# Key latents and queries in one block of all stages: three query blocks multiplied between the last turns of the key latents

## The chip, the cores and the metric

The program runs on the 8 cores of one Trainium2 chip, each with its own slice of the tokens; no core sends anything to another. The metric is the device time of the slowest core in microseconds (us). On each core TensorE (PE) multiplies, ScalarE (ACT), VectorE (DVE) and GpSimd (POOL) work on tiles in SBUF and PSUM, and SyncE (SP) issues the transfers.

## What is computed

Two layers of a streaming encoder over 1024 tokens of width 2048, in float32. Cut to what this case touches, the first layer is:

```python
h = rmsnorm(x, norm_g)
proj = h @ w_in
c_q, c_kv, k_r, gate = jnp.split(proj, [512, 1024, 1088], axis=-1)
q  = (rmsnorm(c_q,  q_norm_g)  @ w_uq ).reshape(B, S, 16, 128 + 64)
kv = (rmsnorm(c_kv, kv_norm_g) @ w_ukv).reshape(B, S, 16, 128 + 128)
k_r = rope(rmsnorm(k_r, kr_g), cos, sin)          # one rotary key, shared by all heads
o = chunk_causal_attention(q_cat, k_cat, v, 192 ** -0.5)
x = x + (o * silu(gate)) @ w_o
```

The second layer (shared keys and values, sliding-window attention with sinks, a gate, and an output product) follows it.

## The kernel before

Every core computes the key latents (c_kv and k_r) of all 1024 tokens, and queries, gate and the rest for its own 128 tokens and 64 before them (LIVE = 192). Each float32 operand is split into a rounded part (hi, made by ACT) and a rest (lo, made by DVE), and a product takes two or three passes of PE over these parts.

Four classes make four stages: KeyLatents, Queries, LatentAttention and SecondLayer. Each has a function per engine (sync, gpsimd, tensor, scalar, vector), and each engine runs what stands there in the order written; semaphores are all that orders engines among themselves. The last three stages share one `nc.Block()`, in which an engine goes from one stage to the next with no meeting of the engines. KeyLatents has a block of its own (L255), closed by `cleanup_on_exit` in `encoder` (L2001): all engines meet, its semaphores are cleared, all meet again, and Queries begins.

**KeyLatents.** Eight tiles t of 128 tokens. For each tile PE makes 96 products (`project`, L172 to L174) into two PSUM banks. ACT copies them out (`take_c`, L439) and sums squares (L443), DVE makes the mean (L519), POOL the root (L341), DVE the norm of the latents (L529) and of the rotary key (L531), PE turns the latents (`turn_c`, L378), ACT rounds them (`round_c`, L448), and DVE makes the rest (L537). The rotary key is rotated by POOL (L281 to L286; by DVE for tile 7), turned by PE (`turn_kr`, L386, in two halves of four tiles), rounded by ACT (`round_kr`, L454) and split by DVE (`rest_kr`, L543). `square_x` (L433) sums the squares of each token's row, after a transfer `load_rows` (L302). After the last product of tile 7, PE turns seven of the eight rotary keys, then waits for the norm of tile 7.

**Queries.** Its weights are a `WeightStream` named `query_w`: blocks of 512 KB in a ring of six places, each rounded by ACT (L144) and split by DVE (L158) before PE uses it. Blocks 0 to 7 make c_q, blocks 8 to 15 the first quarter of the gate. A block of these kinds is eight pairs of products, each one L182 with 384 columns and one L183 with 192. Six blocks are loaded early by KeyLatents' SP, after tile 7's `x_lo_made` and after all of `square_x` (`x_squared`). In Queries ACT and DVE first split blocks 0 to 3, then ACT writes `qr_seen` (L845), both wait for the constants (`consts_loaded`, transfers of L699 and L701; `consts_made`, POOL's L707 to L720), and from then on block n + 4 is split while PE is at block n. A dictionary `beside` places small steps after a block n: "diagonal" (DVE, L900), "spread" (PE, L788) and its copy (DVE, L969), "pick" (PE, L738) and its copy (DVE, L972).

Of the kernel before, what the change touches and what calls it, by code (L numbers as in the profile page):

```python
# [22 lines left out]
P = 128  # L23
# [50 lines left out]
class WeightStream:  # L74
# [3 lines left out]
    def __init__(self, nc, name, ring, blocks, depth, early=0, gains=None, raw_depth=None):  # L78
# [3 lines left out]
        self.loaded = [nc.alloc_semaphore(f"{name}_loaded{r}") for r in range(self.raw_depth)]  # L82

    def place(self, sb, sem, rest=None, pairs=None):
# [8 lines left out]
        self.hi_made, self.lo_made, self.used = (sem(f"{self.name}_{n}") for n in ("hi_made", "lo_made", "used"))  # L93

    def load_early(self, sp, before=None):

        held = before.raw_depth if before is not None else 0
        for n in (*range(held, self.early), *range(min(held, self.early))):
            if n < held:
                sp.wait_ge(before.lo_made if before.apart else before.used,  # L100
                           max(m for m in range(len(before.blocks)) if m % held == n) + 1)
            self.start_load(sp, n)
# [11 lines left out]
    def load(self, sp, n):  # L114
        if n < self.early or n >= len(self.blocks):
            return
        if n >= self.raw_depth:
            sp.wait_ge(self.lo_made if self.apart else self.used, n - self.raw_depth + 1)
        self.start_load(sp, n)

    def wait_split(self, eng, n):
        eng.wait_ge(self.lo_made, n + 1)
# [8 lines left out]
    def round(self, act, n):  # L131
# [3 lines left out]
        act.wait_ge(self.loaded[n % self.raw_depth], 16 * (n // self.raw_depth + 1))  # L135
        if self.apart and n >= self.depth:
            act.wait_ge(self.used, n - self.depth + 1)
# [9 lines left out]
    def rest(self, dve, n):  # L147
# [3 lines left out]
        dve.wait_ge(self.hi_made, n + 1)  # L151
# [45 lines left out]
class KeyLatents:  # L197


    def __init__(self, nc, io, keep):  # L200
# [3 lines left out]
        self.ws = WeightStream(nc, "latent_w", None, blocks, len(blocks), gains=gains)  # L204

    def build(self, nc, queries):
        io, keep, ws = self.io, self.keep, self.ws
        with ExitStack() as ctx:
# [26 lines left out]
            x_hi, x_lo = (sb(n, [P, 2, KD, P], F32R) for n in ("x_hi", "x_lo"))  # L235
# [6 lines left out]
            TURNED, KEYS_TURNED = 6, 4  # L242
# [12 lines left out]
            block = ctx.enter_context(nc.Block())  # L255
# [32 lines left out]
            @block.sync  # L288
            def _(sp):
# [45 lines left out]
            @block.gpsimd  # L335
            def _(pool):
# [22 lines left out]
            @block.tensor  # L359
            def _(pe):  # L360
                def project(t, k):
                    b = t % 3 * 2
# [8 lines left out]
                def turn_c(t):  # L371
# [3 lines left out]
                    if t >= 2:  # L375
                        pe.wait_ge(c_lo_made, t - 1)
                    for r in range(KR):
# [4 lines left out]
                def turn_kr(half, tiles):  # L382

                    for t in tiles:
                        pe.wait_ge(kr_rotated, 2 * (t + 1))
                        last = nc.tensor.transpose(banks[:, KEYS_TURNED + half, t % (NT // 2) * P:(t % (NT // 2) + 1) * P],  # L386
# [10 lines left out]
                for t in range(TOGETHER, NT):  # L397
# [11 lines left out]
                    if t == NT - 1:  # L409
# [1708 lines left out]
```

## Time and profile before

| | us |
|---|---|
| time before, median of 2 runs | 900.22 (899.78 to 900.65) |
| the profiled execution: its own time | 901.07 |
| the profiled execution: span of its slowest core (core 2) | 899.3 |
| PE busy / DVE busy / ACT busy / POOL busy in that span | 845.7 / 585.9 / 542.6 / 198.9 |

The span runs from the first to the last instruction of the core; the rest of the execution's time lies around it. Overlapping PE operations are counted once. "L182" is line 182 of the kernel. In a row of a timeline the first number is the start, the second the duration of the group, and in brackets stands how long the engine was idle before it and which instruction ended that. The granted clock is the share of TensorE's full speed that it was given; 1.00 is 2.4 GHz and 0.50 is 1.2 GHz.

### The profile page before, as it was taken

What the parts mean: (1) busy time and instruction counts of PE and PEld (TensorE: products, weight loads), DVE (VectorE), ACT (ScalarE), POOL (GpSimd) and SP (SyncE); (2) the same over time, 40 slices, a digit from 0 to 9 for tenths busy, and PEclk for the clock granted to TensorE, in tenths of its full rate; (3) what the DMA queues carried; (4) which work ended last, traced back from release to release, by engine and by line L of the source; (5) the groups of instructions that cost most, each with busy time, mean ns of one, the idle gap of its engine ahead of it and who ended that gap; (6) DMA issues with size and microseconds to landing.
All of it is one profiled execution on the core that took longest, in us unless ns stands there. A gap on an engine that the chain in (4) does not pass through costs nothing. (4 is left out here: it accounts for less than half of the span.)

```text
span 899.3 us, 14534 instructions; the slowest of 8 cores (888.2 to 899.3 us)
## 1 busy us (share of the span) xinstructions
PE 845.7 (94%) x5530; PEld 773.7 (86%) x5530; DVE 585.9 (65%) x1116; ACT 542.6 (60%) x1132; POOL 198.9 (22%) x299
## 2 busy tenths in 40 slices
PE   6999959999999999999999999979899997989896
PEld 6999959999999999999999999959899876867675
DVE  4433237789973456556565555567679399989975
ACT  5464446688655655656665565554456577777754
POOL 0112221010014333333333333200113023221100
PEclk9999988999999999999999999989999999999998
DMA  8856368658720011000000004013788488789785
GB/s 238 260 154 216 101 195 264 177 178 233 207 71 25 24 37 35 24 25 25 24 24 24 25 24 141 24 48 106 233 282 303 154 300 276 239 281 310 270 250 203
DMA packets 42629, 135.58 MB, mean 151 GB/s; under 512 B 8000, under 2 KB 8448, under 8 KB 40896
## 3 DMA queue, kind: packets, MB, share of 16 engines
q1 hardware_dynamic: 42560, 134.65, 47.4%
q8 instruction: 44, 0.72, 0.3%
q14 instruction: 25, 0.20, 0.1%
HBM read 133.58 MB, written 1.05 MB: 150 GB/s over the span
## 5 line engine op out<-in xcount | busy, mean ns | idle before, releaser
L153 DVE TENSOR_TENSOR sl_second_w_pairs<-ring,sl_second_w_pairs 128x1024 fp32r<-128x1024 f32 x136 | 166.9, 1245 | 44.8 <-ACT sl_second_w_pairs L139 44.2
L139 ACT ACTIVATE sl_second_w_pairs<-ring 128x1024 fp32r<-128x1024 f32 x136 | 139.5, 1054 | 46.4 <-DMA ring<-in_oa_blocks 19.8
L172 PE MATMUL la_kv<-la_kv_w_hi,c_hi 128*128 128x256 f32 x512 | 149.2, 291 | 0.0
L174 PE MATMUL la_kv<-la_kv_w_hi,c_lo 128*128 128x256 f32 x512 | 144.7, 283 | 0.0
L173 PE MATMUL la_kv<-la_kv_w_lo,c_hi 128*128 128x256 f32 x512 | 144.6, 282 | 0.0
L182 PE MATMUL q_banks<-x_both,q_query_w_hi 128*128 128x384 f32 x320 | 95.4, 369 | 5.6 <-DVE q_query_w_lo L158 5.6
L172 PEld LDWEIGHTS la_kv<-la_kv_w_hi,c_hi 128*128 128x128 f32 x512 | 97.7, 191 | 0.2 <-DVE la_v_lo L1319 0.2
L173 PEld LDWEIGHTS la_kv<-la_kv_w_lo,c_hi 128*128 128x128 f32 x512 | 97.8, 191 | 0.0
L174 PEld LDWEIGHTS la_kv<-la_kv_w_hi,c_lo 128*128 128x128 f32 x512 | 97.6, 191 | 0.0
L183 PE MATMUL q_banks<-x_both,q_query_w_lo 128*128 128x192 f32 x320 | 81.3, 254 | 0.0
L182 PE MATMUL sl_banks<-qn,sl_second_w_pairs 128*128 128x384 f32 x256 | 76.4, 369 | 4.8 <-DVE sl_second_w_pairs L153 2.7
L1086 POOL TENSOR_SCALAR la_r_k<-la_r_k 128x2 f32<-128x2 f32 x64 | 28.2, 440 | 194.1 <-ACT la_k_squares L1228 192.8
L172 PE MATMUL kl_banks<-kl_latent_w_hi,kl_x_hi 128*128 128x288 f32 x224 | 68.0, 304 | 0.1
L173 PE MATMUL kl_banks<-kl_latent_w_lo,kl_x_hi 128*128 128x288 f32 x224 | 67.0, 299 | 0.0
L182 PEld LDWEIGHTS q_banks<-x_both,q_query_w_hi 128*128 128x128 f32 x320 | 61.6, 193 | 6.1 <-DVE q_query_w_lo L158 6.0
L174 PE MATMUL kl_banks<-kl_latent_w_hi,kl_x_lo 128*128 128x288 f32 x224 | 66.7, 298 | 0.0
L1319 DVE TENSOR_TENSOR la_v_lo<-la_kv,la_v_hi 128x256 fp32r<-128x256 f32 x64 | 27.0, 422 | 59.6 <-ACT la_v_hi L1222 59.6
L183 PE MATMUL sl_banks<-qn,sl_second_w_pairs 128*128 128x192 f32 x256 | 65.0, 254 | 0.0
L158 DVE SCALAR_TENSOR_TENSOR q_query_w_lo<-ring,x_gain,q_query_w_hi 128x512 fp32r<-128x512 f32 x80 | 55.3, 752 | 14.8 <-ACT q_query_w_hi L144 14.8
L183 PEld LDWEIGHTS q_banks<-x_both,q_query_w_lo 128*128 128x128 f32 x320 | 62.7, 196 | 0.0
L1221 ACT ACTIVATE la_k_rows<-la_kv 128x256 f32<-128x256 f32 x64 | 24.6, 384 | 56.5 <-PE la_kv L174 56.1
L1333 DVE TENSOR_TENSOR la_pt<-la_turned,la_pt 128x384 fp32r<-128x384 f32 x58 | 32.2, 555 | 38.0 <-ACT la_pt L1254 38.0
(263 smaller groups left out, 2247.5 us busy)
## 6 DMA issues: line engine op xcount, KB each, us to landing
ring<-in_b_in_blocks SPq DMA_DIRECT2D x64, 512.0 KB, 5.4
ring<-in_gate_blocks SPq DMA_DIRECT2D x32, 512.0 KB, 5.3
ring<-in_oa_blocks SPq DMA_DIRECT2D x32, 512.0 KB, 8.4
ring<-in_ob_blocks SPq DMA_DIRECT2D x32, 512.0 KB, 6.0
ring<-in_x_rows SPq DMA_DIRECT2D x8, 1024.0 KB, 5.5
ring<-in_ukv_blocks SPq DMA_DIRECT2D x16, 512.0 KB, 3.6
ring<-in_q_blocks SPq DMA_DIRECT2D x16, 384.0 KB, 4.0
ring<-in_x_tiles SPq DMA_DIRECT2D x5, 1024.0 KB, 9.2
```

The source lines that it names most:

```text
L139: self.nc.scalar.activation(hi, raw, ACT.Copy).then_inc(self.hi_made, 1)
L153: self.nc.vector.tensor_tensor(lo, raw, hi.bitcast(F32), ALU.subtract).then_inc(self.lo_made, 1)
L158: last = self.nc.vector.scalar_tensor_tensor(out=lo[:, part], in0=raw[:, part], scalar=gain, in1=hi[:, part].bitcast(F32), op0=ALU.mult, o ...
L172: nc.tensor.matmul(to, a_hi, b_hi, start=clear, stop=False, skip_group_check=True)
L173: nc.tensor.matmul(to, a_hi, b_lo, start=False, stop=False, skip_group_check=True)
L174: return nc.tensor.matmul(to, a_lo, b_hi, start=False, stop=last, skip_group_check=True)
L182: nc.tensor.matmul(banks[:, f, 0:2 * LIVE], hi, flat(both[:, kk, :, :]), start=kk == 0, stop=False, skip_group_check=True)
L183: last = nc.tensor.matmul(banks[:, f, 0:LIVE], lo, both[:, kk, 0, :], start=False, stop=kk == kt - 1, skip_group_check=True)
L1086: nc.gpsimd.tensor_scalar(r, r, 1.0 / NOPE, EPS, ALU.mult, ALU.add).then_inc(rk_mean, 1)
L1221: nc.scalar.activation(k_rows[k % 2][:, tiles, :], bank[:, :, 0:NOPE], ACT.Copy).then_inc(k_copied, 1)
L1319: nc.vector.tensor_tensor(v_lo[k % 3][:, tiles, :], kv[(k * STEPS + e) % 2][:, :, NOPE:KVW], v_hi[k % 3][:, tiles, :].bitcast(F32), ALU.su ...
L1333: nc.vector.tensor_tensor(pt_pairs[1][:, g, :, :], turned_probs(a, g), pt_pairs[0][:, g, :, :].bitcast(F32), ALU.subtract).then_inc(t_free, 1)
```

## The change

KeyLatents joins the block of all stages: it hands over its five functions as the other stages do, its own block and the meeting after it are gone, and one `cleanup_on_exit` stands around everything. PE multiplies the first three query blocks (`BEGUN = 3`) inside KeyLatents: after tile 7's products come the first four rotary turns, blocks 0 and 1, the turn of tile 7's latents, block 2, and the last four rotary turns. ACT and DVE split query blocks 0 to 3 at places in KeyLatents' order. SP loads query blocks 0 to 3 without waiting for `x_squared`; blocks 4 and 5 still wait. What the meeting had ordered is now ordered by waits on KeyLatents' semaphores (`earlier.bank_full` ahead of Queries' SP and POOL work, among others).

```diff
@@ encoder
-            with nc.cleanup_on_exit():
-                latents.build(nc, queries)
+            latents.build(nc, queries)
...
+        with nc.Block() as block:
+            @block.sync
+            def _(sp):
+                latents.sync(sp)
+                queries.sync(sp)
...
@@ KeyLatents, SP
                 sp.wait_ge(x_lo_made, parts_done(NT - 1))
-                sp.wait_ge(x_squared, NT)
-                queries.load_early(sp)
+                for n in range(queries.ws.early):
+                    if n == TOGETHER * D // (PER_BLOCK * BANK):
+                        sp.wait_ge(x_squared, NT)
+                    queries.ws.start_load(sp, n)
@@ KeyLatents, PE
-                    if t == NT - 1:
-                        pe.wait_ge(c_copied, NT - 2)
-                        turn_kr(0, range(NT // 2))
-                turn_kr(1, range(NT // 2, NT - 1))
+                turn_kr(0, range(NT // 2))
+                pe.wait_ge(c_copied, NT - 1)
+                queries.multiply(pe, 0)
+                queries.multiply(pe, 1)
                 turn_c(NT - 1)
-                turn_kr(1, range(NT - 1, NT))
+                queries.multiply(pe, 2)
+                turn_kr(1, range(NT // 2, NT))
@@ KeyLatents, ACT
                 square_x(7)
+                act.wait_ge(bank_full, NT - 1)
+                queries.ws.round(act, 0)
+                queries.ws.round(act, 1)
                 round_c(6)
                 take_c(7)
                 round_kr(0)
+                queries.ws.round(act, 2)
+                queries.ws.round(act, 3)
                 round_c(7)
                 round_kr(1)
@@ KeyLatents, DVE
                 norm_c(6)
+                queries.ws.rest(dve, 0)
+                queries.ws.rest(dve, 1)
                 rest_c(6)
                 mean_c(7)
+                rest_kr(0)
                 norm_c(7)
+                queries.ws.rest(dve, 2)
                 dve.wait_ge(kr_normed, NT)
                 rotate(dve, nc.vector, NT - 1)
-                rest_kr(0)
+                queries.ws.rest(dve, 3)
                 rest_c(7)
                 rest_kr(1)
@@ Queries, the steps beside the blocks
-            at(0, "diagonal", 0)
-            at(2, "spread", 0)
-            at(4, "pick", 0)
+            at(3, "diagonal", 0)
+            at(4, "spread", 0)
+            at(6, "pick", 0)
@@ Queries, SP and POOL
+                sp.wait_ge(earlier.bank_full, NT)
+                pool.wait_ge(earlier.bank_full, NT)
```

The rest of the diff goes with this. The four weight streams use one set of semaphores (`loaded`, `hi_made`, `lo_made`, `used`), each counting on from the stream ahead of it (`follows`), and several chains of small steps that had a semaphore each count on one (`rx_step`, `rq_step`, `v_step`, `h_gained`). The hi and lo parts of the query weights lie in one tile `query_w_pairs`, placed where KeyLatents' split tokens of tile 6 and 7 were (hence the wait for `bank_full`). PSUM banks are dealt anew: c_q, later gate quarters and the first two query pairs in banks 0 to 3, the first gate quarter in banks 4 to 7, the rotary halves in banks 7 and 6.

How the instructions stand on PE before, from tile 7's last product on (L386 is the turn of rotary keys, L378 that of latents, L182 and L183 a pair of a query block):

```order
L174 MATMUL kl_banks<-kl_latent_w_hi,kl_x_hi 128x288
L386 MATMUL kl_banks<-ident,small 128x128 x7
L378 MATMUL kl_banks<-ident,small 128x128 x4
L386 MATMUL kl_banks<-ident,small 128x128
L208 UNCONDITIONAL_BRANCH
L2026 UNCONDITIONAL_BRANCH
L182 MATMUL q_banks<-x_both,q_query_w_hi 128x384
L183 MATMUL q_banks<-x_both,q_query_w_lo 128x192
```

And now (L409 turns rotary keys, L400 latents, L201 and L202 are the pair; 16 pairs stand between the first L409 and L400, 8 behind L400):

```order
L409 MATMUL kl_banks<-ident,small 128x128 x4
L201 MATMUL q_banks<-x_both,q_query_w_pairs 128x384
L202 MATMUL q_banks<-x_both,q_query_w_pairs 128x192
...
L400 MATMUL kl_banks<-ident,small 128x128 x4
L201 MATMUL q_banks<-x_both,q_query_w_pairs 128x384
L202 MATMUL q_banks<-x_both,q_query_w_pairs 128x192
...
L409 MATMUL kl_banks<-ident,small 128x128 x4
```

Blocks 0 and 1 moved ahead of the turn of tile 7's latents and block 2 ahead of the last four rotary turns.

On ACT before, from the last sum of squares on (L433; L448 rounds latents, L439 and L443 take tile 7, L454 rounds rotary keys, L144 rounds query blocks, two rows to a block, L845 writes the query mask rows):

```order
L433 ACTIVATE ring,x_power<-ring 128x2048
L448 ACTIVATE c_hi<-kl_banks 128x4x128
L439 ACTIVATE small<-kl_banks 128x576
L443 ACTIVATE small,kl_r_c<-small 128x512
L443 ACTIVATE small,kl_r_c<-small 128x64
L454 ACTIVATE kr_hi<-kl_banks 128x512
L448 ACTIVATE c_hi<-kl_banks 128x4x128
L454 ACTIVATE kr_hi<-kl_banks 128x512
L208 UNCONDITIONAL_BRANCH
L2032 UNCONDITIONAL_BRANCH
L144 ACTIVATE q_query_w_hi<-ring,x_gain 128x512 x8
L845 ACTIVATE qr_seen<-q_seen 64x3072
```

And now, from the same place:

```order
L456 ACTIVATE ring,x_power<-ring 128x2048
L163 ACTIVATE q_query_w_pairs<-ring,x_gain 128x512 x4
L471 ACTIVATE c_hi<-kl_banks 128x4x128
L462 ACTIVATE small<-kl_banks 128x576
L466 ACTIVATE small,kl_r_c<-small 128x512
L466 ACTIVATE small,kl_r_c<-small 128x64
L477 ACTIVATE kr_hi<-kl_banks 128x512
L163 ACTIVATE q_query_w_pairs<-ring,x_gain 128x512 x4
L471 ACTIVATE c_hi<-kl_banks 128x4x128
L477 ACTIVATE kr_hi<-kl_banks 128x512
L891 ACTIVATE qr_seen<-q_seen 64x3072
L163 ACTIVATE q_query_w_pairs<-ring,x_gain 128x512 x16
```

The roundings of blocks 0 and 1 moved ahead of the taking of tile 7, those of 2 and 3 behind it, and the writing of the mask rows stays behind the last rotary rounding and ahead of block 4.

On DVE now, behind the last rotary rest (L570; L177 is the rest of a query block, two rows to a block, L946 the diagonal, L1013 the copy of the spread):

```order
L570 TENSOR_TENSOR kr_mask<-kl_banks,kr_hi 64x512
L177 SCALAR_TENSOR_TENSOR q_query_w_pairs<-ring,x_gain,q_query_w_pairs 128x512 x8
L946 TENSOR_SCALAR q_x_diagonal<-ident,q_r_tokens 128x128
L946 TENSOR_SCALAR q_x_diagonal<-ident,q_r_tokens 128x64
L177 SCALAR_TENSOR_TENSOR q_query_w_pairs<-ring,x_gain,q_query_w_pairs 128x512 x2
L1013 COPY q_r_rows<-q_banks 128x192
```

Before, ten rows of rests (blocks 0 to 4) stood ahead of the diagonal; now four rests of blocks (4 to 7) stand between the last rotary rest and the diagonal, which PE's spread after block 4 waits for.

## Rows read from the trace of the kernel before

**Rows 1.** The page: PE's busy time, and its granted clock in 40 slices.
```profile
PE 845.7 (94%) x5530; PEld 773.7 (86%) x5530; DVE 585.9 (65%) x1116; ACT 542.6 (60%) x1132; POOL 198.9 (22%) x299
...
PEclk9999988999999999999999999989999999999998
```

**Rows 2.** Timeline of PE: start, us, operation, idle before and its releaser.
```profile
121.93 0.82 PE L386 MATMUL kl_banks<-ident,small 128*128 128x128 f32 x6
126.81 0.48 PE L386 MATMUL kl_banks<-ident,small 128*128 128x128 f32 x1 [4.07 <-POOL small L286]
...
133.92 0.69 PE L182 MATMUL q_banks<-x_both,q_query_w_hi 128*128 128x384 f32 x1 [5.57 <-DVE q_query_w_lo L158]
...
138.83 0.57 PE L182 MATMUL q_banks<-x_both,q_query_w_hi 128*128 128x384 f32 x1
...
139.37 0.53 PE L182 MATMUL q_banks<-x_both,q_query_w_hi 128*128 128x384 f32 x1
...
143.23 0.36 PE L182 MATMUL q_banks<-x_both,q_query_w_hi 128*128 128x384 f32 x1
...
143.52 0.56 PE L788 MATMUL q_banks<-q_x_diagonal,q_ones 128*128 128x192 f32 x2
...
155.72 0.36 PE L182 MATMUL q_banks<-x_both,q_query_w_hi 128*128 128x384 f32 x1
```

**Rows 3.** Timeline of ACT around the seam of the two stages.
```profile
117.62 1.92 ACT L433 ACTIVATE ring<-ring 128x2048 f32<-128x2048 f32 x1 [3.32 <-DMA ring<-in_x_rows]
...
122.12 0.65 ACT L439 ACTIVATE small<-kl_banks 128x576 f32<-128x576 f32 x1 [0.99 <-PE kl_banks L174]
...
123.67 0.57 ACT L454 ACTIVATE kr_hi<-kl_banks 128x512 fp32r<-128x512 f32 x1
...
131.09 5.01 ACT L144 ACTIVATE q_query_w_hi<-ring,x_gain 128x512 fp32r<-128x512 f32 x8 [1.82 <-PEq L2001]
136.12 2.76 ACT L845 ACTIVATE qr_seen<-q_seen 64x3072 fp32r<-64x3072 f32 x1
```

**Rows 4.** Timeline of DVE, same stretch.
```profile
124.96 0.80 DVE L529 SCALAR_TENSOR_TENSOR small<-small,kl_r_c 128x512 f32<-128x512 f32 x1 [0.82 <-POOL kl_r_c L341]
...
126.86 0.23 DVE L281 TENSOR_TENSOR small<-small 128x64 f32<-128x64 f32 x1 [0.90 <-POOL small L286]
...
127.60 0.68 DVE L543 TENSOR_TENSOR kr_mask<-kl_banks,kr_hi 64x512 fp32r<-64x512 f32 x1
...
132.45 6.01 DVE L158 SCALAR_TENSOR_TENSOR q_query_w_lo<-ring,x_gain,q_query_w_hi 128x512 fp32r<-128x512 f32 x8 [2.36 <-ACT q_query_w_hi L144]
...
142.99 0.44 DVE L900 TENSOR_SCALAR q_x_diagonal<-ident,q_r_tokens 128x128 f32<-128x128 f32 x2
143.35 2.73 DVE L158 SCALAR_TENSOR_TENSOR q_query_w_lo<-ring,x_gain,q_query_w_hi 128x512 fp32r<-128x512 f32 x4
```

**Rows 5.** Timeline of SP: when transfers were issued.
```profile
112.04 0.33 SPq L302 DMA_DIRECT2D ring<-in_x_rows  x1
119.72 3.80 SPq L105 DMA_DIRECT2D ring<-in_c_blocks  x6
```

**Rows 6.** Transfers: KB each, us from issue to landing; that last x_rows, first block, sixth block.
```profile
ring<-in_x_rows SPq DMA_DIRECT2D x1, 1024.0 KB, 5.6
...
ring<-in_c_blocks SPq DMA_DIRECT2D x1, 512.0 KB, 4.6
...
ring<-in_c_blocks SPq DMA_DIRECT2D x1, 512.0 KB, 9.9
```

**Rows 7.** Timeline of POOL: first and last operation on the queries' tables.
```profile
135.63 0.68 POOL L716 TENSOR_TENSOR q_cos<-q_cos,q_rope_gain 128x192 f32<-128x192 f32 x1 [3.24 <-DMA q_sin<-in_sin_live]
...
139.86 0.23 POOL L720 TENSOR_SCALAR q_nope_gain<-q_nope_gain 128x1 f32<-128x1 f32 x1
```

**Rows 8.** Timeline of PE after another idle stretch, to where the clock is back.
```profile
78.17 1.06 PE L378 MATMUL kl_banks<-ident,small 128*128 128x128 f32 x4 [1.90 <-DVE small L529]
...
81.67 0.31 PE L174 MATMUL kl_banks<-kl_latent_w_hi,kl_x_lo 128*128 128x288 f32 x1
```

More of the change, by code:

```diff
@@ L99, in load_early @@
             if n < held:
-                sp.wait_ge(before.lo_made if before.apart else before.used,
-                           max(m for m in range(len(before.blocks)) if m % held == n) + 1)
+                before.wait_free(sp, max(m for m in range(len(before.blocks)) if m % held == n))
             self.start_load(sp, n)
@@ L596, with __init__ @@
     UNITS = 3
[L598 removed]
+    SPARE = 120
+    BEGUN = 3
+    def __init__(self, nc, io, keep, follows):
         self.io, self.keep = io, keep
@@ new lines, in multiply @@
+            def multiply(pe, n):
+                s, kind, i, k, kt = plan[n]
+                ws.wait_split(pe, n)
+                out = bank(kind, i)
+                if k == 0 and kind == "gate":
+                    if i == 1:
+                        pe.wait_ge(q_copied, 2)
+                    if i == 0:
+                        pe.wait_ge(earlier.kr_lo_made, 2)
+                        pe.wait_ge(earlier.c_lo_made, NT)
+                        pe.wait_ge(rx_step, 5)
+                        pe.wait_ge(rx_step, 7)
+                    else:
+                        pe.wait_ge(gate_added, i)
+                if k == 0 and kind == "q":
+                    if i == 0:
+                        pe.wait_ge(c_split, SUB)
+                        pe.wait_ge(rq_step, 5)
+                    if i == 2:
+                        pe.wait_ge(gate_added, 1)
+                    if i >= 2:
+                        pe.wait_ge(q_copied, i - 1)
+                    turned = last_below(i, i // TRIPLE * TRIPLE)
+                    if turned >= 0:
+                        pe.wait_ge(q_split, 2 * turned + 2)
+                for kk in range(k, k + PER_BLOCK):
+                    if kind == "q":
+                        for t, rows in tiles:
+                            cols = OWN_COLS if t == 0 else HALO_COLS
+                            last = three_passes(nc, out[0:rows, t, 0:SLABW], (cq_hi[:, kk, cols], cq_lo[:, kk, cols]),
+                                                ws.part(n, kk - k, 0, SLABW), kk == 0, kk == kt - 1)
+                    else:
+                        last = feature_slab(nc, ws, n, kk - k, out, x_both, kk, kt)
+                last.then_inc(ws.used, 1)
+                for what, m in beside.get(n, ()):
+                    if what == "spread":
+                        pe.wait_ge(rx_step, 3)
+                        pe.wait_ge(consts_made, MADE)
+                        pe.wait_ge(earlier.c_copied, NT)
+                        nc.tensor.matmul(banks[:, SUB, 0:LIVE], ones[:, :], x_diagonal[:, :], start=True, stop=True)\
+                            .then_inc(rx_step, 1)
+                    elif what == "pick":
+                        pe.wait_ge(rx_step, 5)
+                        totals(r_rows, SUB + 1, ident[:, 0:1]).then_inc(rx_step, 1)
+                    elif what == "q_totals":
+                        pe.wait_ge(c_summed, 1)
+                        totals(c_sum, 0, ones[:, 0:1]).then_inc(c_totalled, 1)
+                    elif what == "turn":
+                        turn(pe, m)
@@ L800, in scalar @@
+            def tensor(pe):
+                for n in range(self.BEGUN, len(plan)):
+                    multiply(pe, n)
             def scalar(act):
@@ L952, in norm_heads @@
                             .then_inc(q_normed, 1)
-                for n in range(AHEAD):
-                    ws.rest(dve, n)
                 dve.wait_ge(consts_loaded, 16 * CONSTS)
@@ L1995, in encoder @@
             kept(place, keep, "left", ("small", [P, HEADS * 2 * LIVE], F32), ("ring", [P, 7, PER_BLOCK * BANK], F32))
-            stages = [stage(nc, io, keep) for stage in (KeyLatents, Queries, LatentAttention, SecondLayer)]
-            latents, queries, attention, second = stages
+            latents = KeyLatents(nc, io, keep)
+            queries = Queries(nc, io, keep, latents.ws)
+            attention = LatentAttention(nc, io, keep, queries.ws)
+            second = SecondLayer(nc, io, keep, attention.ws)
             keys = whole.enter_context(ExitStack())
```

377 lines of the change are left out of this document (175 added, 202 removed).

## Prediction, made before the changed kernel ran

> **What bounds the kernel now.** I read the page first. PE is busy for 845.7 of 899.3 us, 94%; no other engine passes 65%, and the granted clock has dips in slices 6 and 7, which is 112 to 157 us [rows 1]. So the kernel is bound by PE, and time can only come from stretches where PE stands or runs slow. Next I listed PE's idle stretches. The two longest behind its start are next to each other, at the seam of KeyLatents and Queries: 4.07 us for the rotation of tile 7's rotary key on POOL, then 5.57 us until the first query block has been split [rows 2]. The second holds the meeting of the engines and the semaphore clearing: PE's last turn ended at 128.35 (133.92 - 5.57), ACT started the first query block at 131.09, DVE its rest at 132.45, and PE began at 133.92 [rows 2 to 4]. Behind them the clock stays at its lower level, 1.2 GHz: a pair takes 0.54 us at 138.83 and 0.29 us at 143.23, and full speed is back at 139.37 [rows 2].
>
> What the seam costs: idle 4.07 + 5.57 = 9.64. From 133.92 to 139.37 ten pairs took 5.45 where 10 x 0.29 = 2.9 would do: 2.5. The five turns between the waits took 128.35 - 126.81 = 1.5, where six took 0.82: 0.9 more. Together 13.0 us. The change can't win more than that here. Past 139.4 PE does not stand in Queries: from the spread at 143.52 to the first gate pair (block 8) at 155.72 it does five blocks, spread and pick in 12.2 us without a gap [rows 2]. So I compare the start of block 8, 155.7 before, and take what is gained there as gained at the end: behind it both kernels give every engine the same work.
>
> **The changed seam, step by step.** Full-speed block 8 x 0.29 = 2.3 us; rounding of a block on ACT 5.01/4 = 1.25 [rows 3]; its rest on DVE 2.73/2 = 1.4 (6.01/4 = 1.5 beside ACT and POOL) [rows 4]. I add 0.1 per handover.
>
> - **Transfers.** The last x_rows was issued at 112.04 and landed after 5.6, at 117.6 [rows 5, 6]. Blocks 0 to 3 now follow it at once, since tile 7's split is long done, instead of from 119.72. Six blocks issued from 119.72 to 123.2 landed from 124.3 (+4.6) to 133.1 (+9.9) [rows 5, 6], that is one per 1.76 us, and nothing says that a queue this full is served out of turn. So blocks 0 to 3 land at 119.4, 121.1, 122.9 and 124.6, blocks 4 and 5 (after `x_squared` at 119.6) at 126.4 and 128.1.
> - **ACT.** Last sum of squares to 119.6 [rows 3], block 0 to 120.9, block 1 (landed 121.1) to 122.4, latents of tile 6 to 123.0; then tile 7 is taken, 0.9 later than before (122.12). It took 1.6 to the next operation [rows 3], so 124.5; first rotary half to 125.1, block 2 to 126.3, block 3 to 127.5.
> - **DVE.** Rests of blocks 0 and 1 done at 122.3 and 123.9, tile 6's rest 124.5, mean of tile 7, first rotary rest to 125.8. The norm started 2.84 after tile 7 was taken before (124.96 against 122.12) [rows 3, 4]; now 123.0 + 2.84 = 125.85, to 126.85 with the key's. Rest of block 2 to 128.2; rotation 0.8 (126.86 to 127.68) [rows 4] to 129.0; rest of block 3 to 130.4.
> - **PE.** Products end at 122.1; four rotary turns to 122.7; block 0 to 125.0; block 1 to 127.3; turn of tile 7 to 127.8; 0.4 wait for block 2's rest, block 2 128.2 to 130.5; four rotary turns to 131.05; block 3 (rest done at 130.4) to 133.35. Both old waits are filled.
> - **What is late next: block 4.** ACT stands in its order behind the second rotary half (131.05 + 0.6), then writes the mask rows, 2.76 us [rows 3], to 134.4, then rounds block 4 to 135.7; DVE's rest to 137.1. PE waits from 133.35 to 137.2: 3.85 us. This cover is gone because before, these 2.76 us lay beside blocks 0 to 3 on PE.
> - **The constants.** ACT also needs POOL's tables. Their transfers are issued once tile 7's products are done (122.1) and queue behind blocks 4 and 5, landing about 129.1; the tables took 140.1 - 135.6 = 4.5 [rows 7], so 133.6. Hidden, with 0.8 to spare.
> - **The spread.** It now stands behind block 4 on PE, and its diagonal on DVE behind the rests of blocks 5, 6 and 7. DVE: 137.15, 138.5, 139.9, 141.25, diagonal 0.44 [rows 4], so 141.7. Block 4 would be done at 139.5 at full speed.
> - **Clock.** After 1.90 us idle at 76 to 78 us the lower level held from 78.17 to 81.67, 3.5 us [rows 8]. After 3.85 idle I expect the same: 3.5 us from 137.2 do the work of 1.75, and block 4 ends at 141.2 rather than 139.5. PE would wait for the diagonal anyway, so this costs nothing: spread at 141.8.
> - **To block 8.** Spread, blocks 5 to 7 and pick: 12.2 - 2 x 2.3 = 7.6. Block 8 starts at 149.4. Its copies and splits on DVE are done by then (rest of block 10 about 146.3, the pick's copy right after the pick).
>
> 155.7 - 149.4 = 6.3 us gained. The same as a sum: 13.0 removed, and new waits of 0.4 + 3.85 + (141.8 - 137.2 - 2.3 = 2.3) = 6.6. The other edits cost nothing that I can find. Shared semaphores count up in the order in which one engine raises them, so no wait moves. The banks dealt anew bring waits for work done long before (the third query pair needs the first gate quarter, done before that pair begins). One clearing at the end takes the place of two.
>
> **A rule weighed against it.** Beside the rests POOL now works on the tables too. In the trace eight rests in a row took 6.01 (0.75 each), partly beside POOL's tables, and four took 2.73 (0.68 each) with POOL idle [rows 4, 7]: at most 0.07 each. If instead the two engines excluded each other, the tables would be held for the 1.4 of block 3's rest and end at 135.0, block 4's rounding at 136.3, block 8 at 150.0: gain 5.7. The Trainium skill (SBUF — State Buffer, Who interferes with whom) states such exclusion for a VectorE operation with two SBUF inputs against a GpSimd operation that reads SBUF. By that rule the gain is 5.7; by the trace's difference, 6.3.
>
> **The rivals.**
> - **Tables late (0.2).** If the constants land 2 to 4 us later, or the exclusion above holds throughout, the tables pass 134.4 and set block 4. Everything from there shifts with them: tables at 137 give block 8 at 152, gain 3.5 to 4. For it: two 96 KB transfers behind 1 MB, and POOL before waited 3.24 for them [rows 7]. Against: the 0.8 to spare. Time 895 to 898.
> - **Nearly the whole gain (0.15).** PE does not wait at block 4: block 8 at 133.35 + 4 x 2.3 + 0.7 = 143.3, gain 12.4; half of it gives 9. It needs ACT to reach block 4 three us earlier than its order and [rows 3] allow. Time 888 to 892.
> - **No gain (0.1).** The blocks land late or PE's clock drops inside the seam: at the lower level blocks 0 to 3 cost 4 x 2 = 8 us more (0.54 against 0.29 a pair). It needs an idle stretch of about 1.9 us ahead of block 0 or 1 [rows 8]. Time 898 to 902.
> - **Slower (0.04).** ACT takes tile 7 only after block 1's rounding. Each us that block 1 lands past 121.1 moves the taking, the norm, block 2's rest, the second rotary half and block 4 by a us. The gain is gone when it lands at 127.4, and 18 us slower needs 145. Issued at 112.8, that is a flight of 14.6 us, where the longest of a queue of six was 9.9 [rows 6]. Time 902 to 908.
> - **As worked out (0.51).** Gain 5 to 8, 892 to 895.
>
> **The numbers.** The profiled execution took 901.07, span 899.3, 0.85 above the median 900.22; 901.1 - 6.3 = 894.8 for it and 893.9 against the median, which I give. The range 890 to 898 holds the likeliest case, the late tables and the lesser part of the whole gain: 0.8. A measurement of this kernel can tell about 2% (18 us) from no change. No case but a tail reaches that: faster 0.01, same 0.98, slower 0.01.
>
> **What would show it.** Right: no idle of over 0.6 on PE between tile 7's products and block 3; an idle of 3 to 4.5 us ahead of block 4, ended by DVE's rest behind ACT's rounding; a wait at the spread for the diagonal; block 8 near 149. Wrong: ACT waiting for a block's landing ahead of tile 7; ACT idle ahead of block 4, ended by POOL; the old length of the stages behind changed by over 2 us, which would mean that the gain does not carry.

## The result and the profile after

The changed kernel took 895.93 us (median of 13 runs, the fastest 893.34) against 901.33 (median of 12, the fastest 899.78) for the kernel before on the same chip: ratio 0.9944, 95% interval 0.9926 to 0.9961. Times 901.33 that is 5.0 us less, 3.5 to 6.7. Medians are over all executions; a ratio and its interval leave out those in which part of the chip ran at a lowered clock. The profiled execution took 894.91.

Page of the changed kernel: PE's busy time is what it was, the span is shorter, and the dips of the granted clock at the seam are fewer [rows 1].

```profile
span 893.1 us, 14511 instructions; the slowest of 8 cores (883.9 to 893.1 us)
...
PE 846.1 (95%) x5530; PEld 771.8 (86%) x5530; DVE 585.2 (66%) x1116; ACT 542.8 (61%) x1132; POOL 198.4 (22%) x299
...
PEclk9999998999999999999999999999999998999999
```

Timeline of PE in its slowest core, core 4 (L201 is a query pair, L409 and L400 the turns, L833 the spread):

```profile
121.52 0.29 PE L193 MATMUL kl_banks<-kl_latent_w_hi,kl_x_split 128*128 128x288 f32 x1
121.65 0.60 PE L409 MATMUL kl_banks<-ident,small 128*128 128x128 f32 x4
123.32 0.41 PE L201 MATMUL q_banks<-x_both,q_query_w_pairs 128*128 128x384 f32 x1 [1.07 <-DVE q_query_w_pairs L177]
...
127.92 0.60 PE L400 MATMUL kl_banks<-ident,small 128*128 128x128 f32 x4
129.34 0.45 PE L201 MATMUL q_banks<-x_both,q_query_w_pairs 128*128 128x384 f32 x1 [0.82 <-DVE q_query_w_pairs L177]
...
131.71 0.60 PE L409 MATMUL kl_banks<-ident,small 128*128 128x128 f32 x4
...
138.69 0.69 PE L201 MATMUL q_banks<-x_both,q_query_w_pairs 128*128 128x384 f32 x1 [4.01 <-DVE q_query_w_pairs L177]
...
142.53 0.57 PE L201 MATMUL q_banks<-x_both,q_query_w_pairs 128*128 128x384 f32 x1
143.06 0.81 PE L833 MATMUL q_banks<-q_x_diagonal,q_ones 128*128 128x192 f32 x2
...
151.09 0.37 PE L201 MATMUL q_banks<-x_both,q_query_w_pairs 128*128 128x384 f32 x1
```

Both old waits (4.07 and 5.57, [rows 2]) are gone. A new one of 4.01 stands ahead of block 4, and block 4 runs at the lower clock: eight pairs from 138.69 to 143.06, 0.55 each. (The granted clock was 0.50 from 136.75 to 143.58.) The last row is the start of block 8.

I measure every kernel by its **seam**: from the end of tile 7's products to the start of block 8, here 151.09 - (121.52 + 0.29) = 29.28. One profiled execution gives eight seams, one a core. Their mean is 33.64 before and 28.25 now: 5.4 less, as much as the time within its interval. Ahead of the seam the mean of the eight cores is 120.4 before and 120.0 now, and from block 8 to the end of the span 740.6 and 740.3. So the gain is made at the seam and carried to the end.

The seams of the changed kernel, core 0 to 7, are 29.58, 27.26, 29.51, 26.69, 29.28, 27.65, 26.93 and 29.06. Four of them are near the 27.3 of the prediction (149.4 - 122.1), their mean 27.13; four are two us longer. ACT shows why. Core 4, then core 5:

```profile
118.49 1.92 ACT L456 ACTIVATE ring<-ring 128x2048 f32<-128x2048 f32 x1 [4.47 <-DMA ring<-in_x_rows]
...
120.40 1.32 ACT L163 ACTIVATE q_query_w_pairs<-ring,x_gain 128x512 fp32r<-128x512 f32 x2
122.17 1.33 ACT L163 ACTIVATE q_query_w_pairs<-ring,x_gain 128x512 fp32r<-128x512 f32 x2 [0.46 <-DMA ring<-in_c_blocks]
...
132.35 0.60 ACT L477 ACTIVATE kr_hi<-kl_banks 128x512 fp32r<-128x512 f32 x1 [3.19 <-PE kl_banks L409]
132.97 2.77 ACT L891 ACTIVATE qr_seen<-q_seen 64x3072 fp32r<-64x3072 f32 x1
135.75 7.46 ACT L163 ACTIVATE q_query_w_pairs<-ring,x_gain 128x512 fp32r<-128x512 f32 x12
```
```profile
113.45 1.92 ACT L456 ACTIVATE ring<-ring 128x2048 f32<-128x2048 f32 x1 [2.60 <-DMA ring<-in_x_rows]
```

SP issued the last x_rows of these two cores at:

```profile
111.75 0.33 SPq L322 DMA_DIRECT2D ring<-in_x_rows  x1
```
```profile
108.58 0.33 SPq L322 DMA_DIRECT2D ring<-in_x_rows  x1
```

From issue to ACT's start it took 118.49 - 111.75 = 6.74 in core 4 and 113.45 - 108.58 = 4.87 in core 5. Over the eight cores: 7.07, 4.80, 6.82, 4.96, 6.74, 4.87, 5.22, 6.85, where the kernel before has 4.74 to 5.58 in all. In each pair of cores (0 and 1, 2 and 3, 4 and 5, 6 and 7) exactly one is late, and it is the one that issues later. (Each core's times count from its own first instruction; that the two cores of a pair start together is assumed.) The transfer windows of core 4, then core 5 (columns: stretch, its length, busy time and count of PE, PEld, DVE, ACT and POOL, granted clock, DMA share, GB/s):

```profile
110.00:112.00 2.00, 2.00 (x18) 2.00 (x17) 0.15 (x1) 1.72 (x2) 0.00 (x0) 1.00 0.00 0
112.00:114.00 2.00, 2.00 (x18) 2.00 (x17) 0.34 (x2) 0.58 (x1) 1.49 (x5) 1.00 0.00 0
114.00:116.00 2.00, 2.00 (x17) 2.00 (x16) 1.55 (x3) 0.02 (x1) 0.53 (x2) 1.00 0.90 315
116.00:118.00 2.00, 2.00 (x17) 2.00 (x16) 0.00 (x0) 0.00 (x0) 0.00 (x0) 1.00 0.95 279
```
```profile
110.00:112.00 2.00, 2.00 (x17) 2.00 (x16) 1.12 (x2) 0.60 (x1) 1.28 (x5) 1.00 0.83 328
112.00:114.00 2.00, 2.00 (x17) 2.00 (x16) 0.43 (x2) 0.55 (x1) 0.00 (x0) 1.00 1.01 412
114.00:116.00 2.00, 2.00 (x17) 2.00 (x16) 0.00 (x0) 2.00 (x4) 0.00 (x0) 1.00 1.03 420
116.00:118.00 2.00, 2.00 (x18) 2.00 (x17) 1.29 (x2) 2.00 (x5) 0.00 (x0) 1.00 0.99 352
```

Core 4's x_rows was issued at 111.75, and until 114 nothing moved: its first packets came 2.3 us after the issue, where those of core 5 came after 0.9 (its issue was at 108.58). Over the eight cores it is 0.9 in the four that are on time and 2.1 to 2.5 in the four that are late. So 1.2 to 1.6 us of the lateness, which is 1.6 to 2.3 within a pair, passes before anything moves. Once it moved, the late load got 315 and 279 GB/s, where core 5's got 328 from 110 to 112: that is the lesser part. Core 5, three us ahead, draws its query blocks meanwhile at up to 420. The Trainium skill (HBM Reference, Specifications (TRN2)) says that two cores share a memory domain: about 425 GB/s for a core alone, about 358 each when both stream. The late load stayed below that share, but so did the 328 of the one that was on time, so the share alone does not account for the lateness.

The runs below bear the pattern out. In this kernel and the seven others in which blocks follow the last x_rows at once, the core that issues later has the longer flight in all 32 pairs. In join_only and blocks_late, where no block follows, 15 of 16 flights are 4.7 to 5.1 (the other 6.1). In the three kernels that issue blocks ahead of x_rows, it is the core that issues earlier in all 12 pairs. So the loads of one core bear on those of its partner. What holds back the first packet is not shown, and no run stopped one core of a pair.

### The profile page after: what moved, and what is told of

Same layout as the page of the kernel before. It is cut to its first block and busy times, and to the rows that moved or that the text cites. A ratio compares the mean times of both kernels' runs of the same rounds, so it can differ in the third digit from the quotient of the medians.

```text
span 893.1 us, 14511 instructions; the slowest of 8 cores (883.9 to 893.1 us)
## 1 busy us (share of the span) xinstructions
PE 846.1 (95%) x5530; PEld 771.8 (86%) x5530; DVE 585.2 (66%) x1116; ACT 542.8 (61%) x1132; POOL 198.4 (22%) x299
## 5 line engine op out<-in xcount | busy, mean ns | idle before, releaser
L201 PE MATMUL q_banks<-x_both,q_query_w_pairs 128*128 128x384 f32 x320 | 95.5, 369 | 5.9 <-DVE q_query_w_pairs L177 5.9
L202 PE MATMUL q_banks<-x_both,q_query_w_pairs 128*128 128x192 f32 x320 | 81.1, 253 | 0.0
L201 PE MATMUL sl_banks<-qn,sl_second_w_pairs 128*128 128x384 f32 x256 | 75.4, 366 | 3.7 <-issue 2.1
L191 PE MATMUL kl_banks<-kl_latent_w_hi,kl_x_split 128*128 128x288 f32 x224 | 67.3, 300 | 0.1
L177 DVE SCALAR_TENSOR_TENSOR q_query_w_pairs<-ring,x_gain,q_query_w_pairs 128x512 fp32r<-128x512 f32 x80 | 55.3, 749 | 18.4 <-ACT q_query_w_pairs L163 18.4
L201 PEld LDWEIGHTS q_banks<-x_both,q_query_w_pairs 128*128 128x128 f32 x320 | 61.2, 191 | 6.7 <-DVE q_query_w_pairs L177 5.3
L192 PE MATMUL kl_banks<-kl_latent_w_lo,kl_x_split 128*128 128x288 f32 x224 | 66.4, 296 | 0.0
L193 PE MATMUL kl_banks<-kl_latent_w_hi,kl_x_split 128*128 128x288 f32 x224 | 66.2, 296 | 0.0
L202 PE MATMUL sl_banks<-qn,sl_second_w_pairs 128*128 128x192 f32 x256 | 64.7, 253 | 0.0
L202 PEld LDWEIGHTS q_banks<-x_both,q_query_w_pairs 128*128 128x128 f32 x320 | 62.3, 195 | 0.0
```

The lines of the kernel that those rows point to most:

```text
L177: last = self.nc.vector.scalar_tensor_tensor(out=lo[:, part], in0=raw[:, part], scalar=gain, in1=hi[:, part].bitcast(F32), op0=ALU.mult, o ...
L191: nc.tensor.matmul(to, a_hi, b_hi, start=clear, stop=False, skip_group_check=True)
L192: nc.tensor.matmul(to, a_hi, b_lo, start=False, stop=False, skip_group_check=True)
L193: return nc.tensor.matmul(to, a_lo, b_hi, start=False, stop=last, skip_group_check=True)
L201: nc.tensor.matmul(banks[:, f, 0:2 * LIVE], hi, flat(both[:, kk, :, :]), start=kk == 0, stop=False, skip_group_check=True)
L202: last = nc.tensor.matmul(banks[:, f, 0:LIVE], lo, both[:, kk, 0, :], start=False, stop=kk == kt - 1, skip_group_check=True)
```

## The experiments

Each was timed against the kernel before on its chip. The seam is the mean of eight cores, in brackets against before (33.64).

| kernel | seam, us | ratio (95%) |
|---|---|---|
| changed | 28.25 (-5.4) | 0.9944 (0.9926 to 0.9961) |
| join_only | 31.37 (-2.3) | 0.9983 (0.9964 to 1.0002) |
| split_no_fill | 28.48 (-5.2) | 0.9950 (0.9934 to 0.9966) |
| blocks_late | 33.22 (-0.4) | 0.9997 (0.9968 to 1.0027) |
| blocks_first | 28.06 (-5.6) | 0.9931 (0.9904 to 0.9958) |
| mask_late | 27.90 (-5.7) | 0.9930 (0.9904 to 0.9956) |
| diag_early | 27.96 (-5.7) | 0.9934 (0.9905 to 0.9962) |
| busy_wait | 29.06 (-4.6) | 0.9956 (0.9928 to 0.9985) |
| busy_wait_diag | 25.89 (-7.7) | 0.9910 (0.9882 to 0.9938) |
| free_block4 | 22.61 (-11.0) | 0.9886 (0.9859 to 0.9913) |
| free_block4_first | 22.44 (-11.2) | 0.9874 (0.9851 to 0.9897) |
| free_no_fill | 28.60 (-5.0) | 0.9956 (0.9937 to 0.9974) |
| no_waits | 27.12 (-6.5) | 0.9930 (0.9910 to 0.9949) |

In every row the seam's difference lies inside the interval of the time's (a ratio of 0.99 is 9 us), so the seams carry the comparisons below. Each is from one execution, and a late x_rows shifts a core by two us, so differences of 0.2 or 0.3 are not told from nothing.

### Parts of the change

**split_no_fill**: ACT, DVE and SP as changed, but PE multiplies no query block before its last turn.

```diff
                 turn_kr(0, range(NT // 2))
+                turn_kr(1, range(NT // 2, NT - 1))
+                turn_c(NT - 1)
+                turn_kr(1, range(NT - 1, NT))
                 pe.wait_ge(c_copied, NT - 1)
-                queries.multiply(pe, 0)
-                queries.multiply(pe, 1)
-                turn_c(NT - 1)
-                queries.multiply(pe, 2)
-                turn_kr(1, range(NT // 2, NT))
...
-    BEGUN = 3
+    BEGUN = 0
```

> As the changed kernel, but PE makes all last turns first and then blocks 0, 1, 2; ACT and DVE keep their changed order. Theory (what PE fills before the turns is given back at block 4, since ACT's mask rows and block 4 follow the last rotary rounding): PE waits about 5 us in two pieces around the turn of tile 7, starts block 0 near 129.2 at the lower clock, and does not wait at block 4; seam 28 to 29 us against 28.2 on the mean of the cores of the changed kernel, time within 1.5 us of it, 3.5 to 5 faster than before. Rival (the fill is the gain): 4 us slower than the changed kernel, no better than 1 to 2 faster than before.

Timeline of PE, core 0, the only waits between the products and block 8:

```profile
127.75 0.69 PE L409 MATMUL kl_banks<-ident,small 128*128 128x128 f32 x2 [3.56 <-DVE c_lo L562]
131.64 0.48 PE L409 MATMUL kl_banks<-ident,small 128*128 128x128 f32 x1 [3.21 <-POOL small L307]
```

Seam 28.48, 0.2 from the changed kernel's. PE stands between its turns, and then never at block 4: the mask rows, the tables and the rests of block 4 lie beside blocks 0 to 3, as before. What the three blocks between the turns fill is given back ahead of block 4.

**join_only**: split_no_fill, and the early loads wait for `x_squared` and the splits of blocks 0 to 3 stand at the start of Queries again. The meeting is gone; the rest of the diff (banks, shared counts, and the diagonal, spread and pick two or three blocks later than before) stays as changed.

> KeyLatents in the common block and nothing moved: no query block is split or multiplied ahead of the last turns, all six early loads wait for the sums of squares as before. Theory (the gain is in what fills PE's two waits): only the meeting itself goes, ACT starts block 0 right behind its last rotary rounding (129.3 rather than 131.1), so the seam from tile 7's last product to block 8 falls from 33.6 us by about 1.8, the wait of 4.1 for the rotated key stays, the wait ahead of block 0 is 3.8 instead of 5.6. 1.5 to 2 us faster than the kernel before. Rival (the meeting and the clearing are the cost): nearly all of the 5 us, seam near 28.5.

```profile
125.60 0.33 PE L409 MATMUL kl_banks<-ident,small 128*128 128x128 f32 x1 [4.06 <-POOL small L307]
...
130.51 0.66 PE L201 MATMUL q_banks<-x_both,q_query_w_pairs 128*128 128x384 f32 x1 [3.44 <-DVE q_query_w_pairs L177]
```

The rotary wait stays (4.06) and the second falls from 5.57 to 3.44, in core 0. The meeting, with the rest of the diff, was worth 2.3 us; loading and splitting blocks 0 to 3 early brings 2.9 more (31.37 - 28.48).

**blocks_late**: all as changed, but blocks 0 to 3 also load after `x_squared`.

```diff
-                    if n == TOGETHER * D // (PER_BLOCK * BANK):
+                    if n == 0:
```

> As the changed kernel, but SP loads blocks 0 to 3 only after the last sum of squares, as before the change. Theory (ACT's order makes tile 7 wait for block 1, so that the early load carries the change): block 0 lands near 124.3 and block 1 near 126, tile 7 is taken 4.5 to 5 us later, and everything behind it: 4 to 5 us slower than the changed kernel, equal to the kernel before within 1.5 us. Rival (the load is hidden): within 1 us of the changed kernel.

ACT, then PE, core 0:

```profile
124.89 1.33 ACT L163 ACTIVATE q_query_w_pairs<-ring,x_gain 128x512 fp32r<-128x512 f32 x2 [5.07 <-DMA ring<-in_c_blocks]
...
128.22 0.64 ACT L462 ACTIVATE small<-kl_banks 128x576 f32<-128x576 f32 x1
```
```profile
127.81 0.66 PE L201 MATMUL q_banks<-x_both,q_query_w_pairs 128*128 128x384 f32 x1 [4.35 <-DVE q_query_w_pairs L177]
```

The gain is gone (seam 33.22). ACT stands 5.07 for block 0, and tile 7 is taken at 128.22. But the late tile 7 is not what PE met: in seven of eight cores it did not wait for block 2. It stood 2.92 to 5.38 ahead of block 0, and behind that six to twelve pairs of blocks 0 and 1 ran at the lower clock (0.54 against 0.29 a pair), so that block 2's rest was done when PE came. Only core 2 kept the full clock, and its seam is the shortest, 30.27. The expected time came out, then, by another path: late blocks and a lower clock, which is the prediction's rival "no gain", and not the chain behind tile 7. The change lives on the early load: with late loads its order costs 1.9 us more than joining the blocks alone (33.22 against 31.37).

**blocks_first**: blocks 0 to 3 are issued ahead of the last x_rows rather than behind it.

```diff
+                    if t == NT - 1:
+                        sp.wait_ge(x_lo_made, parts_done(NT - 1))
+                        for n in range(TOGETHER * D // (PER_BLOCK * BANK)):
+                            queries.ws.start_load(sp, n)
...
```

> As the changed kernel, but SP issues blocks 0 to 3 ahead of the last x_rows (near 101, when tile 7's tokens are split) instead of right behind it. Theory (in four cores the last x_rows took 6.7 to 7.1 us instead of 4.8 to 5.6 because it shared memory with the blocks 0 to 3 of a core that was ahead): its flight is 4.7 to 5.6 in all eight cores, the wait of 1.1 to 1.75 us ahead of block 0 is gone, seam near 27 on the mean, 1 to 1.5 us faster than the changed kernel. Rival (the late landing has another cause, such as the place in the core's own queue or the stretch itself): flights stay as they are, no difference.

Seam 28.06, 0.2 less. The last x_rows took 4.95, 6.55, 5.49, 5.39, 5.80, 7.17, 4.85 and 6.13: other cores are late now, but lateness isn't gone. The expected flights of 4.7 to 5.6 in all eight cores did not come. What makes these late was not separated; in core 5 (7.17) its own blocks were still moving when x_rows was issued.

### What holds block 4

**mask_late**: the mask rows are written at block 6 instead of ahead of block 4's rounding. **diag_early**: `at(3, "diagonal")` becomes `at(1, "diagonal")`.

> As the changed kernel, but ACT writes the mask rows (2.77 us) behind the rounding of block 10 instead of ahead of block 4. Theory (the mask rows set block 4, and POOL's tables stand right behind them): block 4's rounding starts when the tables are done, about 1.2 us earlier, PE's wait ahead of block 4 falls from 4.0 to about 2.8, seam 1 to 1.3 us shorter, time 1 to 1.3 less than the changed kernel. Rival 1 (the tables are not in the way): 2.8 us less. Rival 2 (the mask rows are not in the way): no difference.

> As the changed kernel, but DVE makes the diagonal behind the rest of block 5 instead of block 7. Theory (at the lower clock PE's block 4 takes 4.3 us, about as long as DVE needs for the rests of blocks 5 to 7 and the diagonal, so that one hides the other): under 0.3 us of difference. Rival (the diagonal holds the spread, as the sum in the prediction has it at full speed): 2.3 us less.

PE of mask_late, core 4:

```profile
137.77 0.44 PE L201 MATMUL q_banks<-x_both,q_query_w_pairs 128*128 128x384 f32 x1 [2.90 <-DVE q_query_w_pairs L177]
...
142.12 0.59 PE L833 MATMUL q_banks<-q_x_diagonal,q_ones 128*128 128x192 f32 x2 [1.82 <-DVE q_x_diagonal L947]
```

and ACT of that core, whose round of block 4 now waits for POOL's last table:

```profile
134.84 8.70 ACT L163 ACTIVATE q_query_w_pairs<-ring,x_gain 128x512 fp32r<-128x512 f32 x14 [1.67 <-POOL q_nope_gain L758]
```

Without the mask rows the wait ahead of block 4 falls only to 2.90 in this core, 2.85 to 4.06 over the eight (where it was 3.99 to 4.11): the tables hold it next. In cores 2 and 4 block 4 then runs at full speed, so PE meets the wait for the diagonal, 1.81 and 1.82. In cores 0, 1, 3 and 6 all of block 4 ran at the lower clock, in core 3 behind the same idle:

```profile
136.53 0.69 PE L201 MATMUL q_banks<-x_both,q_query_w_pairs 128*128 128x384 f32 x1 [2.85 <-DVE q_query_w_pairs L177]
```

Seam: 0.35 less. The diagonal alone moves the seam by 0.3. Neither is told from nothing by one execution.

**busy_wait**: 22 products that nothing uses stand ahead of block 4, so that PE's clock doesn't drop. **busy_wait_diag**: the same with the diagonal at block 1.

```diff
+                    if n == 4:
+                        pe.wait_ge(earlier.c_copied, NT)
+                        for m in range(22):
+                            nc.tensor.matmul(banks[:, SUB + 1, 0:2 * LIVE], x_both[:, m % KD, 0, 0:P], ...
...
```

> As busy_wait_diag, but the diagonal stays behind the rest of block 7. Theory (clock and diagonal hide one another, so that each alone is worth little): block 4 at full speed in 2.3 us, then PE waits about 2 us for the diagonal, which may bring the lower clock again in block 5; seam within 1 us of the changed kernel's 28.2. Rival (the clock alone is the cost): seam 25.9 as in busy_wait_diag.

> As diag_early, and PE makes 22 products of 384 columns that nothing uses (into a free PSUM bank) between blocks 3 and 4, about 3.6 us of the 4.0 it waits. Theory (the idle stretch brings the lower clock, which costs 2 us in block 4 and 0.3 to 0.7 behind it): granted clock 1.00 through blocks 4 to 7, block 4 takes 2.3 instead of 4.3, seam 2.2 to 2.8 us shorter, time as much less than the changed kernel. Rival (the lower level has another cause, such as the weights' loads or a budget over a longer time): clock still 0.50 after the wait, no difference.

PE, core 0, of busy_wait and then of busy_wait_diag:

```profile
139.53 0.45 PE L201 MATMUL q_banks<-x_both,q_query_w_pairs 128*128 128x384 f32 x1 [0.18 <-DVE q_query_w_pairs L177]
143.86 0.59 PE L833 MATMUL q_banks<-q_x_diagonal,q_ones 128*128 128x192 f32 x2 [1.81 <-DVE q_x_diagonal L951]
```
```profile
139.65 0.44 PE L201 MATMUL q_banks<-x_both,q_query_w_pairs 128*128 128x384 f32 x1 [0.26 <-DVE q_query_w_pairs L177]
...
142.00 0.51 PE L833 MATMUL q_banks<-q_x_diagonal,q_ones 128*128 128x192 f32 x2
```

busy_wait alone: seam 0.8 longer. Its block 4 ran at full speed in all eight cores, but the spread then waited 1.77 to 1.81 for the diagonal, and in five cores the granted clock was 0.50 for 3.4 us behind that wait. The diagonal alone: 0.3 shorter. Both: 2.4 shorter. Each hides the other, as the prediction said.

**free_block4**: mask rows and the waits for the constants at block 6, diagonal at block 1. **free_block4_first**: with blocks_first's order of loads as well. **free_no_fill**: free_block4 with split_no_fill's order on PE.

```diff
-                nc.scalar.activation(qr_seen[CHUNK:P, :, :], ...
-                act.wait_ge(consts_loaded, 16 * CONSTS)
-                act.wait_ge(consts_made, MADE)
...
+                    if n == 6:
+                        nc.scalar.activation(qr_seen[CHUNK:P, :, :], ...
+                        act.wait_ge(consts_loaded, 16 * CONSTS)
+                        act.wait_ge(consts_made, MADE)
...
```

> As the changed kernel with three moves: the mask rows behind block 10's rounding, the waits of ACT and DVE for the constants behind block 10 too, the diagonal behind block 5's rest; and blocks 0 to 3 issued ahead of the last x_rows. Theory (block 4 waits for nothing but the last rotary rounding, its own rounding and its rest): wait ahead of block 4 falls from 4.0 to about 1 us, clock stays at 1.00, spread without a wait, seam 22.5 to 23.5 us against 28.2, time 4.5 to 5.5 less than the changed kernel and 10 less than the kernel before. Rival (the gain is lost again behind the seam, in transfers or in the queries' own chain): seam shorter as said, time less than 2 us below the changed kernel.

> As free_block4_first, but blocks 0 to 3 are issued behind the last x_rows as in the changed kernel. Theory (the three moves carry the gain, the order of the loads little): wait ahead of block 4 about 1 us, clock 1.00, late landings again in about half of the cores; seam 22.5 to 23.5, 4.5 to 5.5 us less than the changed kernel. Rival (the loads carry a part): seam over 24.5.

> As free_block4, but PE makes all last turns before block 0 (the order of split_no_fill). Theory (the fill is worth something only once block 4 does not wait): seam 28 to 29 us as in split_no_fill, since there PE did not wait at block 4 anyway; so the fill is worth 5 to 6 us here, where it was worth 0.2 between split_no_fill and the changed kernel. Rival (the fill is worth nothing, the three moves are all): seam 23 to 24.

PE of free_block4_first, core 0:

```profile
132.18 0.45 PE L201 MATMUL q_banks<-x_both,q_query_w_pairs 128*128 128x384 f32 x1 [1.04 <-DVE q_query_w_pairs L177]
...
134.54 0.51 PE L835 MATMUL q_banks<-q_x_diagonal,q_ones 128*128 128x192 f32 x2
```

The wait ahead of block 4 is 1.04, the clock stays full, the spread waits for nothing. Seam 22.44, 5.8 less than the changed kernel's, and it leaves no work out. Its ratio of 0.9874 is the lowest of the table, but does not tell it from free_block4 (0.9886, seam 22.61): the order of the loads is worth 0.2 at most. Without the filled turns it is 28.60: **the three blocks between the turns are worth 0.2 us, next to nothing, while block 4 waits (28.48 against 28.25) and 6.0 when it doesn't** (28.60 against 22.61).

**no_waits**: free_block4_first, with ACT's rounds of blocks 0 and 1 ahead of the last sum of squares, and the round and rest of block 4 right behind those of block 3.

> As free_block4_first, and ACT rounds blocks 0 and 1 ahead of the last sum of squares, and block 4 right behind block 3, with DVE's rest of it right behind that of block 3. Theory (nothing is left that PE waits for but block 2's rest): no wait over 0.5 us from tile 7's last product to block 8, clock 1.00; seam 20.7 to 21.5 us (33.6 less the 13.0 that the waits and the clock cost), 1 to 1.5 us less than free_block4_first, 11.5 to 13 less than the kernel before. Rival (the chain of tile 7 moves into PE's way, since its turn of the rotary keys waits for roundings now standing ahead of it): seam no shorter than 22.4.

Blocks 0 to 4 ran without a wait, but the seam was 27.12, where 20.7 to 21.5 was expected. PE, core 0:

```profile
137.47 0.72 PE L837 MATMUL q_banks<-q_x_diagonal,q_ones 128*128 128x192 f32 x2 [4.55 <-issue]
```

"issue" means that the profile shows no releaser. The spread waits for DVE's diagonal, long done, and for `consts_made`, which POOL raises after its tables. About the end of this wait the granted clock was 0.50 for 3.4 to 6.8 us in all eight cores. POOL, then DVE:

```profile
129.19 1.02 POOL L761 TENSOR_SCALAR q_cos<-q_cos 128x192 f32<-128x192 f32 x1
130.28 6.77 POOL L761 TENSOR_SCALAR q_sin<-q_sin 128x192 f32<-128x192 f32 x1
137.13 0.23 POOL L762 TENSOR_SCALAR q_nope_gain<-q_nope_gain 128x1 f32<-128x1 f32 x1
```
```profile
130.17 0.67 DVE L573 TENSOR_TENSOR kr_mask<-kl_banks,kr_hi 64x512 fp32r<-64x512 f32 x1
130.77 1.39 DVE L177 SCALAR_TENSOR_TENSOR q_query_w_pairs<-ring,x_gain,q_query_w_pairs 128x512 fp32r<-128x512 f32 x2
132.09 0.44 DVE L952 TENSOR_SCALAR q_x_diagonal<-ident,q_r_tokens 128x128 f32<-128x128 f32 x2
132.45 4.05 DVE L177 SCALAR_TENSOR_TENSOR q_query_w_pairs<-ring,x_gain,q_query_w_pairs 128x512 fp32r<-128x512 f32 x6
```

The same POOL operation takes 0.69 in the changed kernel, where the tables fall into a gap of DVE's:

```profile
133.52 0.69 POOL L757 TENSOR_SCALAR q_sin<-q_sin 128x192 f32<-128x192 f32 x1
```

In no_waits it took 6.76 to 6.77 in all eight cores. It ends at 137.05, half a us behind DVE's run of rests (136.50). A spread that waits for less than all of `consts_made` was not tried.

## Why the prediction held, and where it missed

893.9 was forecast and 895.93 measured, or 6.3 us of gain and 5.0 (3.5 to 6.7). Of the 2.0 between the two times, 1.1 is the kernel before, whose median rose from 900.22 to 901.33. The time lies in the band that the prediction gave to "tables late" (895 to 898), although the tables were not late, and not in the one given to its own working out (892 to 895). That the profiled execution took 894.91, where 894.8 was forecast for it, is luck: of the 6.2 us that the slowest core's span fell, its seam gave 4.4 (33.64 - 29.28).

- **The old waits gone, block 4 late next: right.** 3.85 forecast ahead of block 4, 3.99 to 4.11 in the eight cores. Its cause, ACT's mask rows behind the last rotary rounding, shows in ACT's rows above (132.97, 2.77). mask_late adds what the prediction called 0.8 to spare: the tables stand right behind.
- **Clock and diagonal: right that they hide each other, mis-sized in the clock.** The step took 3.5 us of low clock, from [rows 8]. In five cores the granted clock was 0.50 for 6.8 us, which took in all of block 4 (4.4 us), so the spread came straight behind block 4. In cores 3, 6 and 7 it was 3.4 us, and only there did PE wait for the diagonal, as forecast, 0.22 to 0.30. The price of the two together, 2.3 forecast, is 143.06 - 138.69 - 2.3 = 2.1.
- **Transfers: the step that failed.** "... landed after 5.6, at 117.6 ... nothing says that a queue this full is served out of turn." It looked at the core's own queue. Four of eight cores got their last x_rows after 6.7 to 7.1, of which 2.1 to 2.5 passed before the first packet. PE stood 1.07 to 1.75 ahead of block 0 in these (none forecast), and 0.36 to 0.88 ahead of block 2 (0.4 forecast), so the sign "no idle of over 0.6" failed there. Four seams of 29.06 to 29.58 in place of 27.3 make up what was forecast too much; the other four bore the working out. The time goes by the slowest core.
- **The rule weighed: the value taken did no harm here, its bound was wrong.** "At most 0.07 each" came from rests whose run met POOL for a part only, and it looked at DVE, not POOL. The changed kernel shows more: block 3's two rests, which met POOL's tables, took 1.75, where block 1's took 1.42 (core 4).

```profile
130.31 1.75 DVE L177 SCALAR_TENSOR_TENSOR q_query_w_pairs<-ring,x_gain,q_query_w_pairs 128x512 fp32r<-128x512 f32 x2
```
```profile
130.81 0.70 POOL L754 TENSOR_TENSOR q_cos<-q_cos,q_rope_gain 128x192 f32<-128x192 f32 x1
```

  That is 0.17 for each rest, which PE did not wait for. In no_waits it was POOL that stood: 0.69 becomes 6.77. The Trainium skill (SBUF — State Buffer, Who interferes with whom) says that a VectorE instruction with two SBUF inputs contends with a GpSimd instruction that reads SBUF, and that the lock on what they share is exclusive. The trace agrees, with a price of 6.1 us here where the prediction's reckoning by the rule had 1.4, one block's rests. That POOL stood behind several rests in a row is what both numbers show; what would have let it in between two is not shown.
- **The rivals.** "Tables late" did not come: they ended at 134.52 in core 4, ahead of the mask rows' end at 135.74. "No gain" asked for about 1.9 us of idle ahead of block 0; it came to 1.75 in core 0, and the granted clock stayed at 1.00 there. blocks_late brought this rival about, and its loss is not that of "slower", whose chain behind tile 7 PE did not meet. "Nearly the whole gain" didn't happen in this kernel, but is what free_block4 makes by freeing block 4: 11.0 at the seam against the 9 to 12.4 given.
- **Not looked at:** what the parts are worth alone. The prediction priced the seam as one walk, so it didn't see that the filled turns bring 0.2 and the early loading and splitting 2.9.

## What to carry to other kernels

A filled wait can be worth nothing until the next thing that it was hiding is looked after: here 0.2 us with block 4 still waiting and 6.0 without. When a transfer is moved earlier, look at what the partner core is loading then, not only at the core's own queue. And before VectorE's operations are packed without gaps, look where GpSimd's small ones will lie, and give what waits for them a count of its own.

## What was not expected of the hardware

- One 128x192 operation on GpSimd lasted 6.77 us beside VectorE's run of operations that read two operands in SBUF, and 0.69 beside an idle VectorE.
- A 1 MB load took 6.7 to 7.1 us in one core of each pair and 4.8 to 5.2 in the other. Most of the difference passed before its first packet moved: 2.1 to 2.5 us after the issue, against 0.9.
- After 3.99 to 4.11 us idle the granted clock was 0.50 for 6.8 us in five cores and for 3.4 in three. In mask_late 2.90 idle was followed by a block at full speed in core 4, and 2.85 by one at 1.2 GHz throughout in core 3; in the kernel before 1.90 was followed by 3.5 us of low clock [rows 8]. The length of the idle stretch alone did not tell what followed.
